# Transposes in 64-row tiles that alternate between row halves and PSUM banks

**Trace summary.** How to read it: one execution, slowest core, us unless ns; L and a number is a source line. 1 busy time by engine, 2 the same in 40 slices (tenths; PEclk the granted TensorE clock), 3 DMA queues, 4 the chain that set the end, 5 groups by cost and what they waited for, 6 DMA issues and landing times.

```text
span 999.2 us, 19155 instructions
## 1 busy us (share of the span) xinstructions
PE 978.2 (98%) x7256; PEld 954.8 (96%) x7256; DVE 632.1 (63%) x1244; ACT 397.0 (40%) x693; POOL 85.7 (9%) x140
## 2 busy tenths in 40 slices
PE   6999999999999999999998999999999999999997
PEld 5999999999999999999998999999999999999997
DVE  5555666757665634345466899625996469965762
ACT  5324434434343422223454555424453135533252
POOL 1032212212100000010011100000000000030000
PEclk9999999999999999999999999999999999999999
DMA  8434222122222222246512623521334223274211
GB/s 210 126 111 131 82 69 58 58 73 64 62 65 64 84 86 76 82 131 193 151 31 59 228 78 92 148 64 45 110 95 133 64 72 98 81 249 136 85 47 50
DMA packets 166198, 98.45 MB, mean 99 GB/s; under 512 B 14657, under 2 KB 162529, under 8 KB 165873
## 3 DMA queue, kind: packets, MB, share of 16 engines
q1 hardware_dynamic: 159904, 79.19, 28.0%
q0 software_dynamic: 4336, 16.67, 4.7%
q10 hardware_dynamic: 1888, 1.64, 0.6%
HBM read 86.79 MB, written 10.75 MB: 98 GB/s over the span
## 4 chain that ended last, share of the span: by engine, by line
PE 91%; DVE 4%; issue 2%; ACT 2%; DMA 0%; DVEq 0%; SPq 0%; ACTq 0%
PE acc L679 35%; PE acc L942 10%; PE acc L943 10%; PE acc L944 10%; PE small L942 6%; PE small L943 6%; PE small L944 6%; PE small L811 1%; PE small L828 1%; PE small L857 1%; PE small L861 1%; PE small L759 1%; PE small L859 1%; PE small L1095 1%; ACT prob L1183 1%
## 5 line engine op out<-in xcount | busy, mean ns | idle before, releaser
L679 PE MATMUL acc<-xh,whi 128*128 128x288 f32 x736 | 163.1, 303 | 1.6 <-DVE wlo L1606 1.5
L679 PE MATMUL acc<-xh,wlo 128*128 128x288 f32 x736 | 157.3, 295 | 0.0
L679 PE MATMUL acc<-xl,whi 128*128 128x288 f32 x736 | 157.2, 295 | 0.0
L1123 ACT ACTIVATE whi<-raw 128x1024 fp32r<-128x1024 f32 (+1 forms) x62 | 62.1, 1001 | 198.3 <-PE acc L679 198.3
L1606 DVE TENSOR_TENSOR wlo<-raw,whi 128x1024 fp32r<-128x1024 f32 (+1 forms) x64 | 74.2, 1160 | 81.1 <-ACT whi L1123 77.7
L679 PEld LDWEIGHTS acc<-xh,whi 128*128 128x128 f32 x736 | 116.9, 189 | 6.1 <-issue 5.0
L679 PEld LDWEIGHTS acc<-xl,whi 128*128 128x128 f32 x736 | 118.1, 188 | 0.0
L679 PEld LDWEIGHTS acc<-xh,wlo 128*128 128x128 f32 x736 | 118.0, 188 | 0.0
L1918 DVE TENSOR_TENSOR wlo<-raw,whi 128x512 fp32r<-128x512 f32 (+2 forms) x93 | 80.9, 871 | 51.1 <-ACT whi L1334 35.4
L942 PE MATMUL acc<-yh,whi 128*128 128x288 f32 x360 | 107.3, 298 | 1.3 <-DVE wlo L1918 1.3
L944 PE MATMUL acc<-yh,wlo 128*128 128x288 f32 x360 | 106.1, 295 | 0.0
(11 more groups left out here) (312 smaller groups left out, 2353.8 us busy)
## 6 DMA issues: line engine op xcount, KB each, us to landing
raw<-in_w_in SPq DMA_DIRECT2D x92, 256.0 KB, 3.1
raw<-in_w_ffn_gate SPq DMA_DIRECT2D x44, 256.0 KB, 3.3
raw<-in_w_ffn_up SPq DMA_DIRECT2D x44, 256.0 KB, 4.0
raw<-in_w_ffn_down SPq DMA_DIRECT2D x32, 256.0 KB, 3.5
res<-x_scratch POOLq DMA_DIRECT2D x16, 288.0 KB, 3.8
raw<-in_w_branch_ret SPq DMA_DIRECT2D x16, 256.0 KB, 3.1
raw<-in_w_out SPq DMA_DIRECT2D x16, 256.0 KB, 4.0
raw<-in_w_ffn_down SPq DMA_DIRECT2D x16, 192.0 KB, 3.7
```

What stands on the lines that cost most here:

```text
L679: ins = nc.tensor.matmul(acc[:, a, hf, 0:HALF], w[:, s, at:at + P], x(k)[:, hf * HALF:(hf + 1) * HALF], start=first and n == 0 and m == 0, ...
L1123: nc.scalar.activation(whi[:, s, 0:n], raw[:, s, 0:n], ACT.Copy).then_inc(hi_ready, 1)
```

**Old kernel.**

| what | value |
| --- | --- |
| time, median of 3 runs (lowest, highest) | 1001.46 us (999.96, 1002.13) |
| the profiled execution's own time | 1001.08 us |
| its span in the profile | 999.2 us |
| TensorE busy | 978.2 us, 98% of the span |
| VectorE busy | 632.1 us, 63% |
| ScalarE busy | 397.0 us, 40% |
| mean granted TensorE clock | 0.996 of full speed |

**Computes.**

```python
D_MODEL = 1024; SEQ = 512; DEC_SEQ = 64; CHUNK = 64; WINDOW = 128
# attention: 8 heads, 2 kv heads, head dim 64; retention: 4 heads, key dim 128, value dim 256; FFN 2816
h = rmsnorm(x, g_mix_pre)
q_a, k_a, v_a, q_r, k_r, v_r, g_r, gate_a, gate_r = split_in(h @ w_in)
o_a, k_state, v_state = attend(q_a, k_a, v_a, attn_sinks)      # softmax over a banded window, with sinks
qr = rotary(q_r, pos)
kr = rotary(k_r, pos) * (RET_KEY_DIM ** -0.5)
o_r, ret_state = retain(qr, kr, v_r)                           # chunkwise recurrence with decay
o_r = head_group_norm(o_r).reshape(B, L, -1) * silu(g_r)
merged = sigmoid(gate_a) * (o_a @ w_branch_attn) + sigmoid(gate_r) * (o_r @ w_branch_ret)
x = x + rmsnorm(merged @ w_out, g_mix_post)
h = rmsnorm(x, g_ffn_pre)
f = (silu(h @ w_ffn_gate) * (h @ w_ffn_up)) @ w_ffn_down
x = x + rmsnorm(f, g_ffn_post)
x = x + (p @ w_ple_proj) * sigmoid(x @ w_ple_gate)
```

**Modification.** Each transpose of 128 source rows becomes two, one of rows 0 to 63 and one of rows 64 to 127, whose outputs of 64 columns go to two different PSUM banks. The first of a group of probabilities, retention outputs or v is a plain matmul by the identity. The copies out of PSUM read both banks. The probabilities of the last block, with 64 queries, stay as they were. Retention's `ret_ot` now lies partly over `ret_dl`, and two waits are added for it; the outputs' transposes wait for the copy of the group just before them, where they waited for the one before that.

```diff
--- before.py
+++ after.py
@@ -137,6 +137,9 @@
 def earlier_use(c):
 
     return 1 if c == 0 else 2
+
+
+TILE = P // 2
 
 
 def block_size(b):
@@ -443,7 +446,8 @@
         acc = ctx.enter_context(nc.psum_tensor("acc", [P, 2, 2, 512], F32))
         small = ctx.enter_context(nc.psum_tensor("small", [P, 2048], F32))
         att = small[:, 0:1024]
-        ret_s, ret_kt, ret_ot = small[:, 1024:1152], small[:, 1152:1280], small[:, 1280:1536]
+        ret_s, ret_kt = small[:, 1024:1152], small[:, 1152:1280]
+        ret_ot = [small[:, 1280 + 512 * u:1408 + 512 * u] for u in range(2)]
         ret_o, ret_dl = small[:, 1536:1792], small[:, 1792:2048]
 
 
@@ -556,6 +560,16 @@
         def halves(ap):
             return ap.rearrange("p (h n) -> p h n", h=2)
 
+        def prob_half(u, tiles):
+
+            t0 = min(tiles)
+            return prob_t[:, t0:, :].rearrange("p t (j n) -> p (t j) n", n=P)[:, :, TILE * u:TILE * (u + 1)]
+
+        def att_half(u, tiles):
+
+            at = GROUP * min(tiles) * TILE
+            return att[:, 512 * u + at:512 * (u + 1)].rearrange("p (j n) -> p j n", n=TILE)
+
         block = ctx.enter_context(nc.Block())
 
 
@@ -792,6 +806,12 @@
             for n in (2, 3):
                 run_unit(unit(U_Q + n), unit(J_Q + n), (xh, xl))
 
+            def turn(out, src, rows, first):
+
+                if first:
+                    return nc.tensor.matmul(out, src, ident[rows, rows], start=True, stop=True)
+                return nc.tensor.transpose(out, src, ident[rows, rows])
+
             def att_piece(piece, p, b):
 
 
@@ -817,8 +837,14 @@
                     pe.wait_ge(att_top, n + 1)
                     for t, nk in tiles.items():
                         for j in range(GROUP):
-                            ins = nc.tensor.transpose(att[0:nk, t * 512 + j * nq:t * 512 + (j + 1) * nq],
-                                                      prob[0:nq, j, t * P:t * P + nk], ident[0:nq, 0:nq])
+                            if nq < P:
+                                ins = nc.tensor.transpose(att[0:nk, t * 512 + j * nq:t * 512 + (j + 1) * nq],
+                                                          prob[0:nq, j, t * P:t * P + nk], ident[0:nq, 0:nq])
+                                continue
+                            for u in range(2):
+                                at, rows = 512 * u + (GROUP * t + j) * TILE, slice(TILE * u, TILE * (u + 1))
+                                ins = turn(att[:, at:at + TILE], prob[rows, j, t * P:(t + 1) * P], rows,
+                                           t == min(tiles) and j == u == 0)
                     ins.then_inc(att_t, 1)
                 elif piece == "C":
                     pe.wait_ge(att_t0, n + 1)
@@ -849,6 +875,7 @@
                     pe.wait_ge(ret_qd, n + 1 + CREDIT)
                     pe.wait_ge(ret_state, n + CREDIT)
                     pe.wait_ge(ret_norm, n + CREDIT)
+                    pe.wait_ge(ret_gated, n + CREDIT)
                     pe.wait_ge(v_rows, 2 * r + 2)
                     v = vr[:, slot, c, :] if isinstance(slot, int) else \
                         vr[:, bass.ds(slot, 1), c, :].rearrange("p a n -> p (a n)")
@@ -861,12 +888,16 @@
                     nc.tensor.matmul(ret_dl, k_dec[:, c % 2, :], v, start=True, stop=True).then_inc(ret_B, 1)
                 elif piece == "C":
                     pe.wait_ge(ret_norm, n + 1 + CREDIT)
+                    pe.wait_ge(ret_state, n + 1 + CREDIT)
 
                     pe.wait_ge(ret_gated, n + CREDIT)
                     pe.wait_ge(ret_sd, 5 * r + min(c + 2, RT) + CREDIT)
                     pe.wait_ge(ret_kd, 5 * r + min(c + 2, RT) + CREDIT)
                     for e in range(EV):
-                        ins = nc.tensor.transpose(ret_ot[:, e * P:(e + 1) * P], o_norm[:, c % 2, e * P:(e + 1) * P], ident)
+                        for u in range(1 if c == RT - 1 else 2):
+                            rows = slice(TILE * u, TILE * (u + 1))
+                            ins = turn(ret_ot[u][:, e * TILE:(e + 1) * TILE], o_norm[rows, c % 2, e * P:(e + 1) * P],
+                                       rows, e == u == 0)
                     ins.then_inc(ret_C, 1)
 
             def v_transposes(e, h):
@@ -876,9 +907,12 @@
                 wait(pe, v_rows, 2 * h + e)
                 pe.wait_ge(att_t1, 2 * h + 2)
                 pe.wait_ge(att_out, 2 * h + 2)
-                for r in range(RT - 1):
-                    nc.tensor.transpose(att[:, r * P:(r + 1) * P], zt[:, a, r * P:(r + 1) * P], ident)
-                nc.tensor.transpose(att[0:DEC, SEQ:SEQ + P], zt[:, a, SEQ:ROWS], ident).then_inc(v_t, 1)
+                for r in range(RT):
+                    size = P if r < RT - 1 else DEC
+                    for u in range(2):
+                        at, cells = 512 * u + r * TILE, slice(TILE * u, TILE * (u + 1))
+                        ins = turn(att[0:size, at:at + TILE], zt[cells, a, r * P:r * P + size], cells, r == u == 0)
+                ins.then_inc(v_t, 1)
 
             def pieces(place, h, b, r, slot):
                 for kind, piece, c in PLACES[place]:
@@ -1090,10 +1124,12 @@
             def y_transposes(n):
 
                 pe.wait_ge(y_ready, n + 1)
-                wait(pe, y_rows, n - 1)
+                wait(pe, y_rows, n)
                 for i in range(HT):
-                    ins = nc.tensor.transpose(side[n % 2][0:HP, i * P:(i + 1) * P],
-                                              yt[:, n % 2, i * HP:(i + 1) * HP], ident)
+                    for u in range(2):
+                        at, cells = 256 * (n % 2) + i * TILE, slice(TILE * u, TILE * (u + 1))
+                        ins = nc.tensor.transpose(side[u][0:HP, at:at + TILE], yt[cells, n % 2, i * HP:(i + 1) * HP],
+                                                  ident[cells, cells])
                 ins.then_inc(y_t, 1)
 
             several("gate", ((0, 0), (1, 0)), yh, yl, ready=lambda k: pe.wait_ge(y_lo, 2 * KD + k + 1),
@@ -1184,11 +1220,12 @@
                                              bias=neg_top[0:nq, j:j + 1], accum_out=den[0:nq, j:j + 1])
                     nc.scalar.activation(sink_exp[0:nq, :], top[0:nq, :], ACT.Exp).then_inc(att_exp, 1)
                 elif piece == "B":
-                    if 0 in tiles:
-                        act.wait_ge(att_t, n + 1)
-                        nc.scalar.activation(prob_t[:, 0, 0:GROUP * nq], att[:, 0:GROUP * nq], ACT.Copy).then_inc(att_t0, 1)
+                    act.wait_ge(att_t, n + 1)
+                    if nq < P:
+                        dst, src = prob_t[:, 0, 0:GROUP * nq], att[:, 0:GROUP * nq]
                     else:
-                        act.sem_inc(att_t0, 1)
+                        dst, src = prob_half(0, tiles), att_half(0, tiles)
+                    nc.scalar.activation(dst, src, ACT.Copy).then_inc(att_t0, 1)
                 elif piece == "C":
                     act.wait_ge(att_pv, n + 1)
                     src = att[:, 0:2 * nq].rearrange("p (j n) -> p j n", j=2)
@@ -1573,7 +1610,8 @@
 
                 act.wait_ge(y_t, n + 1)
                 wait(act, y_out[n % 4], Y_BEFORE[n])
-                nc.scalar.activation(y_row[0:HP, n % 4, :, :].rearrange("p i n -> p (i n)"), side[n % 2][0:HP, 0:HT * P],
+                both = small[0:HP, 1024:2048].rearrange("p (u q i n) -> p q i u n", u=2, q=2, n=TILE)
+                nc.scalar.activation(y_row[0:HP, n % 4, :, :].rearrange("p i (u n) -> p i u n", u=2), both[:, n % 2, 0:HT],
                                      ACT.Copy).then_inc(y_rows, 1)
 
             for n in range(4):
@@ -1722,7 +1760,11 @@
                     ins.then_inc(att_prob, 1)
                 elif piece == "B":
                     dve.wait_ge(att_t, n + 1)
-                    nc.vector.tensor_copy(prob_t[0:tiles[1], 1, 0:GROUP * nq], att[0:tiles[1], 512:512 + GROUP * nq]).then_inc(att_t1, 1)
+                    if nq < P:
+                        dst, src = prob_t[0:tiles[1], 1, 0:GROUP * nq], att[0:tiles[1], 512:512 + GROUP * nq]
+                    else:
+                        dst, src = prob_half(1, tiles), att_half(1, tiles)
+                    nc.vector.tensor_copy(dst, src).then_inc(att_t1, 1)
 
             def row_tile(c):
                 return (c * P, P if c < RT - 1 else DEC)
@@ -1761,9 +1803,9 @@
                 elif piece == "C":
                     dve.wait_ge(ret_C, n + 1 + CREDIT)
                     dve.wait_ge(g_ready, 2 * r + 2)
-                    dst = o_ret[:, span(EV * r, EV), at:at + size]
-                    src = ret_ot.rearrange("p (e n) -> p e n", e=EV)[:, :, 0:size]
-                    gate = gr[:, span(slot, 1), :, at:at + size].rearrange("p a e n -> p (a e) n")
+                    dst = o_ret[:, span(EV * r, EV), at:at + size].rearrange("p e (u n) -> p e u n", n=TILE)
+                    src = small[:, 1024:2048].rearrange("p (u e n) -> p e u n", u=2, n=TILE)[:, 4:4 + EV, 0:size // TILE, :]
```

(9 more changed lines are left out.)

**Effect.** Slower: a run takes 1.2% more time than it did.

| kernel | time, median (lowest to highest) | against before |
| --- | --- | --- |
| before | 1000.71 us (999.44 to 1002.13) | |
| changed | 1012.67 us (1010.70 to 1013.83) | 1.0117, 95% interval 1.0103 to 1.0130 |

What follows compares the result with a forecast made beforehand. It took the kernel as bound by TensorE where the change acts. Saving -5, entries +15.6 and plain matmuls +1.8 summed to +12.4 us; with part of the entries taken as overlapped, +8, it predicted 1009 us, range 996 to 1015.

Steps and rivals of the forecast that it cites:

- Bound by TensorE: Where the change acts, TensorE is busy 978.2 of 999.2 us, so its time in these groups is kernel time.
- a price for each entry into the row halves: At the changed groups, entering and leaving the tiled form costs 0.39 us; 40 more entries add 15.6 us.
- The discount of the sum: Over the whole kernel, part of the entry cost was taken as overlapped, lowering the sum from +12.4 to +8 us.
- The saving: At 184 transposes, paired tiles save at most 9.9 us; half, 5 us, was counted, with a tile every 0.04 us.
- The plain matmul: The first tile of 36 groups is a plain matmul, estimated at 0.05 us each, 1.8 us.
- The waits: New waits on the gated output and on y_row have some 3 and 0.1 us of room and cost little.
- The other side: Entry cost belongs to score matmuls alone, changed transposes enter free and overlap fully: 992.5 us; faster was given 0.18.

**Why the prediction was right, and which terms it had wrong.**

The forecast was slower, 1009 us in a range of 996 to 1015; it measured 1012.67 against 1000.71 before. The direction, the range and the main cause held. The cause is the change of form: TensorE loses about 0.34 us for each group of 64-row tiles that stands between products on all 128 rows, and the change adds 40 such groups to those that were there, 13.3 us in the traces. The plain matmuls cost another 5.4 us, and two tiles that run side by side give back only 9.1.

**Bound by TensorE: right.** It is busy for 98% of both profiled spans, and 12.0 us longer, of the 12.7 us that the spans are apart.

**The main cause, a price for each entry into the row halves: right.** With the outputs' groups of six tiles cut into two and four, two tiles cost 0.39 us, four 0.45 and six 0.50, so 0.34 us are due before the first pair is counted, and the kernel took 1016.03 us in place of 1012.67. The same cut on the full array, in the kernel before, left it at 1000.62 us against 1000.22, and a transpose there costs its 0.11 us and no more. The forecast read 0.39 us for an entry from the score matmuls, which are tiled in the same way, and took 40 of them, 15.6 us. The groups balance as follows: the transposes of 128 rows cost 184 x 0.108 = 19.9 us; their tiles, at 0.055 us for a pair of the outputs and 0.06 for the others, 48 x 0.055 + 136 x 0.06 = 10.8 us; 36 plain matmuls 36 x 0.15 = 5.4 us; and new waits 0.9 us. The groups as a whole grew by (77.8 - 70.5) + (10.0 - 6.7), some 10.5 us, which leaves 10.5 + 9.1 - 5.4 - 0.9 = 13.3 us for the entries. The traces have 25 new ones in the heads and 15 between the products of the outputs, so 0.33 us each. The Trainium skill, "TensorEngine Tiling (Array Packing)", Key Properties, names the drain at a change of mode; what it costs here, 0.34 us, is this trace's.

**The discount of the sum: wrong.** The forecast's own sum was +12.4 us, and it then took a part of the entries as overlapped and said +8. The groups alone in the products show the whole price. Its undiscounted sum was nearly the measured 12.0 us, but by errors that cancelled: the entries were put 2 us too high, and the saving and the plain matmuls, which have opposite signs, each about 4 us too low.

**The saving: the mechanism right, the size cut in half without a reason.** The forecast had two tiles of different row halves run together, which would have saved 9.9 us, and then took a pace between full overlap and none and counted 5. The traces show the full overlap: the two tiles of a pair start 0.003 to 0.01 us apart, and pairs follow each other after 0.055 to 0.06 us, where a transpose of 128 rows takes 0.108. Two tiles of one half cost a group as much as four tiles of both, 0.47 us. With all the tiles of one half ahead of the other's in the program the kernel took 1012.43 us, no more than with turns (1012.67), but TensorE started the tiles in pairs in that kernel too, as long as no more than four of one half came in a row. Where five or eight did, they formed pairs only in part, a tile alone took 0.063 us, and the heads took 1.5 us longer. A kernel that keeps the halves apart in every group wasn't run.

**The plain matmul: mis-sized threefold.** It was put at 0.05 us, 1.8 us in all. With it taken from nine groups and given to sixteen, the groups fell by 0.15 to 0.16 us and rose by 0.12: about 5.4 us for the 36. All of them stand in the heads, whose groups grew by 7.3 us, so most of the heads' loss would go with them.

**The waits: right for retention, short for the outputs.** The added waits of retention cost nothing that the trace shows. That on the copy to `y_row` cost 0.7 us once, where 0.1 us of room was counted as enough. With the outputs' part of the change alone the kernel lost 2.9 us.

**What the groups don't account for.** They grew by 10.5 us, and the medians are 12.0 us apart, the profiled pair 12.7. In the profiled pair the other 2.2 us go with the clock and not with the change. Both kernels open with the same transposes and products, at half the pace at first: two products take 0.68 us until about 19 us in the kernel before and until about 22.4 us in the changed one, and 0.43 after that, which are the clock's two levels, 1.2 and 2.4 GHz. The first score matmul started 1.3 us later. And in the 110 us behind the heads the mean granted clock was 0.98 and 0.97, and the work there took 0.9 us longer. The other profiles say the same: two kernels with the changed transposes came to the full pace by 19.2 us and had 0.98, and reached the scores no later than the kernel before and took as long behind the heads (156.1 us); the changed kernel with the outputs' groups cut came to it at about 22.5 us and had 0.97, and took as long as the changed one in both stretches (66.5 and 157.3 us against 66.6 and 157.0). In the four runs of the changed kernel the time rose as the mean clock fell: 1010.70 us at 0.996, 1011.57 at 0.995, 1013.78 at 0.994, 1013.83 at 0.993. What decides when the clock rises was not tested. So some 10.5 us are the change's own.

**The other side**, 992.5 us with free entries and a full overlap, had its overlap and missed by its entries.

**What to carry to other kernels.**

On this TensorE, row halves are worth it only for groups long enough to pay for the entry: one transpose of 128 rows turned into a pair of tiles saved 0.108 - 0.055 = 0.053 us, and the entry costs 0.34, so by this estimate a group of fewer than seven such transposes between full-array products loses. The groups of eight came out about even (2.62 - 2.50 us, less 0.15 for their plain matmul). Put them next to work that is in the same form (a retention group ahead of the tiled scores rose by 0.06 us, alone by 0.40), and keep plain float32 matmuls out of short groups. Judge such a group by when the next full-array products regain their step, not by the spacing of its own records.

**What was new about the hardware.**

- Transposes of 64 rows to 64 columns ran in pairs, one in each row half: the two started 0.003 to 0.01 us apart, and a pair took 0.055 to 0.06 us, half of the 0.108 us of a full-array transpose of 128 rows and columns. A tile of one half alone took 0.063 us.
- The pairs formed also where the program had three or four tiles of one half ahead of those of the other. With eight of one half in a row they formed only in part (0.048 us a tile, against 0.039 with the halves in turns).
- Leaving the full array for the row halves and coming back cost 0.34 us (0.09 ahead of the first tile, 0.04 behind the first pair, the rest behind the last); one or two full-array transposes between the same products cost 0.11 and 0.22 us, nothing beyond themselves.
- A plain float32 matmul of 64 columns at the head of such a group cost 0.12 to 0.16 us, with 0.16 us between its two records.
